# Four input units of the context's even mixer, moved into the change from the first block's second FFN to the even mixer

## The edit

The four "in" units of "ce" (96 matmuls of 128x256) move out of `even_pe` into a generator `context_in`, which `twin_pe` draws on: unit 0 ahead of the row sums, unit 1 behind them, units 2 and 3 behind `spread_rows`. The `busy` calls there (of 4, 6 and 6) go. ACT and DVE prepare the units that follow (`hi` and `lo`) in between their twin steps. For this the context is normed beside f1: its own copy `CXa` is loaded by POOL, squared at up 6 to 9, summed at up 11, spread at up 13, and its ten steps stand at up 12 to 21. `CX`, the residual, is loaded later. DVE folds the context beside the out units 2 to 5 of "e". "ce" then begins with `over_c`. The norm of f2 loses its place beside the input units: its `norm_sum` and `norm_turn` now stand in the v stage of "ce" (behind the second and fourth v unit), step 0 with the third v unit and steps 1 to 5 with the u units.

```diff
+        def context_in(e):
...
+            for m in range(4):
+                u, bi = u0 + m, 2 + m // 2
...
+                for k in range(8):
...
+                    e.matmul(b, h, CH[:, k, :], start=(k == 0), stop=False)
+                    e.matmul(b, h, CL[:, k, :], start=False, stop=False)
+                    mm = e.matmul(b, lo_, CH[:, k, :], start=False, stop=(k == 7))
...
+                yield m
...
         def twin_pe(e):
+            inputs = context_in(e)
+            next(inputs)
             claim(e, 1)
             e.wait_ge(*pool.of(("ss", "fin", 5)))
             row_sums(e, 1, ssq, True, False)
...
-            busy(e, 4, 0)
...
             bank[1] = (act, ("root", "fin"))
-            busy(e, 6, 0)
+            next(inputs)
             spread_rows(e, n_e)
-            busy(e, 6, 0)
+            run(inputs)
...
         def twin_act(e):
+            hi(e, base["ce", "in"] + 2)
...
+            hi(e, base["ce", "in"] + 3)
+            hi(e, base["e", "in"])
             for j in range(8):
                 norm_high(e, n_e, j)
+                if j == 1:
+                    hi(e, base["e", "in"] + 1)
...
         def even_pe(e, v, after_pair, early=lambda e, m: None, between=lambda: None, out_pair=lambda: None):
...
+            if t == L:
+                run(gemm(e, (tag, "in"), W_EVEN, 4, 8, lambda k: hn.hh[:, k, :t], lambda k: hn.hl[:, k, :t], h_of(hn), t, [0, 1, 2, 3],
+                         lambda m: (act, ("fu", tag, m)), pair=True, hn=hn, after_pair=after_pair))
...
+                if t == LC:
+                    early(e, q)
...
+            if t == LC:
+                fence(e, prev)
+            else:
+                context_in_act(e)
+            for m in range(4 if t == L else 0):
...
             for m in range(4):
                 lo(e, last_unit((tag, "u"), m, 8) + 2)
+                early(e, 8 + m)
...
-        CONTEXT = {-1: (0,), 1: (1,), 2: (2,), 3: (3,), 4: (4, 5), 5: (6,), 6: (7, 8), 7: (9,)}
+        CONTEXT = {("up", 12 + i): (i,) for i in range(10)}
...
-        SPREAD_IN = {0: (0,), 4: (1,), 5: (2,), 6: (3,), 7: (4, 5)}
+        SPREAD_IN = {6: (0,), 8: (1,), 9: (2,), 10: (3,), 11: (4, 5)}
...
+            def context(e, *key):
+                if key == ("up", 11):
+                    norm_sum(e, n_ce, 4)
+                if key == ("up", 13):
+                    norm_turn(e, n_ce, 4)
...
+            def second(e, q):
+                if q == 1:
+                    norm_sum(e, n_f2, 6)
+                if q == 3:
+                    norm_turn(e, n_f2, 6)
...
-            even_pe(e, v_c, lambda: norm_sum(e, n_f2, 6), early=lambda e, m: norm_turn(e, n_f2, 6) if m == 2 else None)
+            even_pe(e, v_c, None, early=second)
```

More of the change, by code:

```diff
@@ L1896, in twin_add, with context_in_act @@
                 e.tensor_tensor(sqg[:, :], sqg[:, :], pr[j % 2][:, :], ALU.add).then_inc(*pool.up(("sg", j)))
+        def context_in(e):
+            u0 = open_units(("ce", "in"), W_EVEN, 4)
+            for m in range(4):
+                u, bi = u0 + m, 2 + m // 2
+                b = BK[bi][:, 256 * (m % 2):256 * (m % 2) + 256]
+                if m % 2 == 0:
+                    claim(e, bi)
+                e.wait_ge(*act.of(("hi", u)))
+                e.wait_ge(*vec.of(("lo", u)))
+                for k in range(8):
+                    e.wait_ge(*vec.of(("h", "ce", k)))
+                    h, lo_ = wh[u % NH][:, k * 128:k * 128 + 128], wl[u % NH][:, k * 128:k * 128 + 128]
+                    e.matmul(b, h, CH[:, k, :], start=(k == 0), stop=False)
+                    e.matmul(b, h, CL[:, k, :], start=False, stop=False)
+                    mm = e.matmul(b, lo_, CH[:, k, :], start=False, stop=(k == 7))
+                mm.then_inc(*pe.up(("unit", u), (("ce", "in"), m)))
+                bank[bi] = (act, ("fu", "ce", m))
+                yield m
+        def context_in_act(e):
+            for i in range(2):
+                e.wait_ge(*pe.of((("ce", "in"), 2 * i + 1)))
+                e.activation(v_c.fT[:, 2 * i:2 * i + 2, :], BK[2 + i][:, :].rearrange("p (m c) -> p m c", m=2), ACT.Copy).then_inc(
+                    *act.up(("fu", "ce", 2 * i), ("fu", "ce", 2 * i + 1)))
         def twin_pe(e):
+            inputs = context_in(e)
+            next(inputs)
             claim(e, 1)
@@ L1949, in scaled @@
                                        op0=ALU.mult, op1=ALU.mult).then_inc(*vec.up(("xs", "e", j)))
-            scaled_and_low(scaled, lambda j: norm_low(e, n_e, j))
+            scaled(0)
+            scaled(1)
+            lo(e, base["e", "in"], False)
+            scaled(2)
+            scaled(3)
+            lo(e, base["e", "in"] + 1, False)
+            for j in range(8):
+                norm_low(e, n_e, j)
+                if j < 4:
+                    scaled(j + 4)
             norm_inverse(e, n_fin)
@@ L1971, in build @@
         n_f2 = norm("f2", X, L, HH, HL, 2, (3, 4), [], b=6)
-        n_ce = norm("ce", CX, LC, CH, CL, 4, (0, 1), [(vec, ("end", "s5"))], b=4)
+        n_ce = norm("ce", CXa, LC, CH, CL, 4, (0, 1), [], b=4)
         n_cf2 = norm("cf2", CX, LC, CH, CL, 4, (3, 4), [], b=4)
@@ L2140, in even_act @@
                     gate(g)
-            beside(e, -1)
             for m in range(8):
@@ L2149, in even_act, with fold @@
             end(act, tag)
+        def fold(e, v, g):
+            tag, t, half = v.tag, v.t, v.half
+            e.wait_ge(*act.of(("fu", tag, g)))
+            f = v.fT[:, g, :]
+            if g == 0:
+                e.memset(v.E[:, :, :], 0.0).then_inc(*vec.up())
+                e.memset(v.D[:, :, 0:1], 0.0).then_inc(*vec.up())
+            e.tensor_tensor(v.S[:, g, 1:half], f[:, 1:half], f[:, t - 1:half:-1], ALU.add).then_inc(*vec.up())
+            e.tensor_tensor(v.D[:, g, 1:half], f[:, 1:half], f[:, t - 1:half:-1], ALU.subtract).then_inc(*vec.up())
+            e.tensor_copy(v.S[:, g, 0:1], f[:, 0:1]).then_inc(*vec.up())
+            if g == 0:
+                e.wait_ge(*vec.now())
+            e.tensor_copy(v.E[:, g, 0:1], f[:, half:half + 1]).then_inc(*vec.up(("fold", tag, g)))
         def even_vec(e, v, early=lambda e, m: None, beside=lambda e, m: None):
             tag, t, nt, hn, half = v.tag, v.t, v.nt, v.hn, v.half
[L2154 to L2165, removed]
             def bias():
@@ L2197, in low @@
                 e.tensor_tensor(hn.hl[:, k, :t], src[:, :t], hn.hh[:, k, :t].bitcast(F), ALU.subtract).then_inc(*vec.up(("ml", tag, k)))
-            for m in range(4):
+            for m in range(4 if t == L else 0):
                 if m:
-                    fold(m - 1)
+                    fold(e, v, m - 1)
                 lo(e, last_unit((tag, "in"), m, 8) + 2)
                 early(e, m)
-                if m == 1 and t == L:
+                if m == 1:
                     bias()
-            fold(3)
+            if t == L:
+                fold(e, v, 3)
             for q in range(4):
@@ L2262, in even_vec @@
             need_mod(e, v.ms, 2)
-            beside(e, -1)
+            if t == LC:
+                e.wait_ge(*d_cx.of("residual"))
             for m in range(8):
@@ L2752, in scalar_program, with context @@
             norm_act(e, n_f1, 5)
-            ffn_act(e, f1)
-            twin_act(e)
[L2756 to L2765, removed]
+            def context(e, *key):
+                if key[0] == "up" and 6 <= key[1] < 10:
+                    for j in (2 * key[1] - 12, 2 * key[1] - 11):
+                        norm_square(e, n_ce, j, d_cx, "cx")
+                for i in CONTEXT.get(key, ()):
+                    norm_step_act(e, n_ce, 4, i)
+            ffn_act(e, f1, context)
+            twin_act(e)
+            even_act(e, v_x, "f1")
             even_act(e, v_c, "e", lambda e, m: [norm_step_act(e, n_f2, 6, i) for i in SPREAD_IN.get(m, ())],
@@ L2811, in gpsimd_program @@
             e.dma_start(dc[:, :], d["dftc"]).then_inc(*d_ev.up("even"))
+            e.dma_start(CXa[:, :, :], d["ctx"]).then_inc(*d_cx.up("cx"))
+            for j in range(1, 8):
+                norm_add(e, n_ce, j)
             twin_add(e)
             end(pool, "f1")
[L2814 to L2817, removed]
+            e.wait_ge(*pe.of(("ac", "e", 3)))
+            e.dma_start(CX[:, :, :], d["ctx"]).then_inc(*d_cx.up("residual"))
             for j in range(1, 8):
```

33 lines of the change are left out of this document (15 added, 18 removed).

## The computation

```python
# end of the first block
x = x + g2 * conv_ffn(h, ffn_w_up[1], ...)          # "f1", the second FFN
x = rms_norm(x) * final_norm_g
# layer 0 of the second block
h   = modulate(x,   norm1_g[0], sh1, sc1)            # rms norm, scale, shift: 512 x 1024
h_c = modulate(ctx, norm1_g[0], csh1, csc1)          # the same for the context: 256 x 1024
y   = even_mixer(h,   w_in, w_s, b_s, w_out)
y_c = even_mixer(h_c, w_in, w_s, b_s, w_out)
x = x + g1 * y
x = x + g2 * conv_ffn_2(modulate(x, norm2_g[0], sh2, sc2), ...)   # "f2"

def even_mixer(h, w_in, w_s, b_s, w_out):
    p = h @ w_in                          # 1024 -> 512 (f) + 512 (u) + 512 (v)
    a = real part of an fft of f over tokens and within 4 groups
    u, v = gelu(p[u]), gelu(p[v])
    b = u * (w_s @ rms_norm(v) + b_s)     # per group and chunk of 128 tokens
    return concat(a, b) @ w_out
```

## Where the time went without the edit

| | |
|---|---|
| three runs, median (lowest, highest) | 2823.46 us (2819.07, 2824.46) |
| profiled execution, its own time | 2819.14 us |
| its span in the profile | 2817.3 us |
| granted TensorE clock, mean | 0.999 |
| busy PE / DVE / ACT / POOL | 2790.8 / 1790.2 / 1100.7 / 444.0 us |

### Profiler output for the unedited kernel

One profiled execution on the slowest core, in us unless ns is written; L12 is line 12 of the kernel. 1 busy time (PEld: TensorE's weight loads), 2 busy tenths in 40 slices (PEclk: granted clock), 3 DMA queues, 4 the chain that ended last, 5 costly groups with the idle time before them and its releaser, 6 DMA issues.

```text
span 2817.3 us, 38185 instructions
## 1 busy us (share of the span) xinstructions
PE 2790.8 (99%) x15294; PEld 2336.1 (83%) x15294; DVE 1790.2 (64%) x2551; ACT 1100.7 (39%) x1559; POOL 444.0 (16%) x391
## 2 busy tenths in 40 slices
PE   8999999999999999999999999999999999999999
PEld 5778778788888888888888888889998887888887
DVE  6456456777667567777646797675775538554443
ACT  4233235333332443323445433234554448442322
POOL 0101111686562100000211100001002124100000
PEclk9999999999999999999999999999999999999999
DMA  7433232455648555454313465553553431132222
GB/s 313 145 136 131 101 120 99 144 190 194 218 158 275 185 172 179 158 189 157 120 68 131 151 202 191 203 172 127 180 180 120 163 116 36 61 105 97 98 97 83
DMA packets 124241, 420.12 MB, mean 149 GB/s; under 512 B 21920, under 2 KB 22432, under 8 KB 122400
## 3 DMA queue, kind: packets, MB, share of 16 engines
q1 hardware_dynamic: 102544, 373.15, 38.4%
q0 software_dynamic: 9520, 35.53, 3.8%
q10 hardware_dynamic: 12000, 9.01, 1.0%
HBM read 400.39 MB, written 19.86 MB: 149 GB/s over the span
## 4 chain that ended last, share of the span: by engine, by line
PE 94%; DVE 3%; ACT 1%; issue 1%; DMA 1%; POOL 0%; SPq 0%; ACTq 0%; DVEq 0%; POOLq 0%
PE bk L112 87%; PE turns L112 6%; PE turns L115 2%; DVE wl L121 1%; ACT wh L118 1%; DVE O L121 0%; DVE sp L121 0%; DMA X<-in_x_dram 0%; ACT tm L118 0%; DMA Ux<-U_d 0%; DVE tm L133 0%; DMA U_d<-tm 0%; ACT L118 0%; POOL pr L121 0%; DVE ctm L133 0%
## 5 line engine op out<-in xcount | busy, mean ns | idle before, releaser
L121 DVE TENSOR_TENSOR wl<-raw,wh 128x1024 fp32r<-128x1024 f32 x506 | 658.2, 1302 | 424.5 <-ACT wh L118 406.1
L112 PE MATMUL bk<-HH,wh 128*128 128x512 f32 x2048 | 802.6, 392 | 3.7 <-DVE wl L121 2.9
L112 PE MATMUL bk<-HH,wl 128*128 128x512 f32 x2048 | 798.0, 390 | 0.0
L112 PE MATMUL bk<-HL,wh 128*128 128x512 f32 x2048 | 787.4, 389 | 0.0
L118 ACT ACTIVATE wh<-raw 128x1024 fp32r<-128x1024 f32 x506 | 531.5, 1052 | 432.4 <-PE bk L112 428.2
L112 PEld LDWEIGHTS bk<-HH,wh 128*128 128x128 f32 x2048 | 384.9, 188 | 89.6 <-issue 6.1
L112 PEld LDWEIGHTS bk<-HL,wh 128*128 128x128 f32 x2048 | 384.9, 188 | 80.5 <-issue 1.0
L112 PEld LDWEIGHTS bk<-HH,wl 128*128 128x128 f32 x2048 | 384.8, 188 | 79.7
L124 DVE CUSTOM_DVE_ANT_0 ttr<-ar,cB 128x1024 f32<-128x1024 f32 x240 | 307.8, 1283 | 7.5 <-DMA ar<-in_ada_dram 0.3
L112 PE MATMUL bk<-gh,wh 128*128 128x512 f32 x704 | 274.2, 389 | 0.0
L112 PE MATMUL bk<-gh,wl 128*128 128x512 f32 x704 | 273.9, 389 | 0.0
(11 more groups left out here) (407 smaller groups left out, 3871.2 us busy)
## 6 DMA issues: line engine op xcount, KB each, us to landing
raw<-in_wts_dram SPq DMA_DIRECT2D x506, 512.0 KB, 3.5
ar<-in_ada_dram SPq DMA_DIRECT2D x176, 512.0 KB, 3.9
first<-in_adaK_dram SPq DMA_DIRECT2D x8, 1024.0 KB, 20.1
F_d<-CA POOLq DMA_DIRECT2D x8, 512.0 KB, 5.2
E_d<-stg ACTq DMA_DIRECT2D x16, 256.0 KB, 2.5
M_d<-K_d POOLq DMA_DIRECT2D x8, 512.0 KB, 10.4
EB<-E_d POOLq DMA_DIRECT2D x8, 512.0 KB, 5.6
EB<-M_d POOLq DMA_DIRECT2D x8, 512.0 KB, 7.3
```

Source lines behind the costliest of these rows:

```text
L112: return Nothing() if self.e is None else self.e.matmul(*a, **k)
L121: return Nothing() if self.e is None else self.e.tensor_tensor(*a, **k)
```

## Measured

Change in run time: +0.18%.

The changed kernel takes 2823.96 us in the median of 15 runs (2821.12 to 2832.5), the kernel before 2819.31 us in 15 runs beside them (2817.27 to 2824.81). The ratio is 1.0018, 95% interval [1.0011, 1.0024]: slower by about 5 us, 0.18%, between 3 and 7 (4.65 between the two medians). The forecast was +4.0 us, inside the 0.2% that it took for no change, and so is the result. The forecast's number, 2827.5, started from a median of before of three runs, 2823.46. Five of the 15 runs of before lie near 2824 and ten near 2819, and two of those three were of the upper group; on the median of 15 the forecast is 2823.3. The profiled execution of before, 2819.14, is an ordinary one by that median, and not the quickest of the three.

What follows compares the result with a forecast made beforehand. PE, busy 99% of the span, was taken to bound the kernel. +6.6 - 11.66 + 2.15 + 4.9 + 0.3 + 1.7 = +4.0 us, so 2827.5 us on the median; range 2819 to 2833.

Steps and rivals of the forecast that it cites:

- The units in the twin change: Between f1 and the mixer: four input units lengthen the 7.09 us stretch by 6.6 us, hiding about 5 of 11.66.
- The first wait: Start of "ce": PE waits at the third over_c for ACT, held by POOL's last f2 sum; +2.15 us.
- The second wait: Beside the u units: nine DVE rows of f2's norm delay unfold to u+19.2; +4.9 us, PE idle some 5 us.
- The removed 11.66: Context's input-unit stretch: 12.87 us less f2's sum and turn goes; with waits, out units start at T0+39.9 against T0+44.47.
- Beside f1: In f1: the context's norm adds DVE rows and ACT squares; +0.3 us for one late turn, 0 to 0.8.
- TensorE's clock: Behind the two new waits: the lower clock costs 0 to 1.7 us each; +1.7 taken, for the longer wait only.
- The first rival: Both waits bring the clock down, or DVE's chain is longer: +5.7 to +8.5 us, 2829 to 2832; chance 0.27.
- The sum: Whole kernel: all terms together give +4.0 us, 2827.5 us on the median; counted as no change.
- the likeliest band: Whole kernel's time: 2825 to 2829 us, with one slowed stretch; chance 0.55.
- The other side: Start of "ce" and u units: waits hidden, POOL ended before T0+1.4; 2818.7 us; chance 0.12 for -5.6 to 0.

Runs made afterwards that it cites:

- filled kernel: Changed kernel with 7 and 19 matmuls on a constant, results unread, put into PE's two new waits; 2820.79 us, ratio 1.0008 to the kernel before.
- kernel with both edits and the first steps sooner: Changed kernel with POOL's mark early, f2's sum, turn and steps beside the v units, and steps 1 and 2 one v unit sooner; 2815.81 us, ratio 0.9984.
- mark: Changed kernel with POOL's end mark of the latents' stage ahead of the sums of f2's norm; 2821.17 us, ratio 1.0006 to the kernel before.
- both: Changed kernel with POOL's end mark early and f2's norm sum, turn and steps 1 to 5 moved earlier, beside the v units; 2816.23 us, ratio 0.9988.
- three, steps: Changed kernel with three input units in the twin change, one at the start of "ce", f2's sum, turn and steps beside the v units; 2818.47 us, ratio 0.9994.
- three, early sum: Three input units in the twin change, steps beside the v units, f2's sum behind the third over_c, its turn behind the first v unit; 2817.03 us, ratio 0.9992.
- kernel with four units and the early sum: Changed kernel, four units in the twin change, POOL's mark early, f2's sum behind the third over_c, turn behind the first v unit; 2815.63 us, ratio 0.9984.
- steps: Changed kernel with f2's norm sum and turn one and two units earlier, steps 1 to 5 beside the v units; 2819.46 us, ratio 1.0002.

## Afterwards

### Why the prediction was right, step by step

- **The units in the twin change.** +6.6 forecast, +6.66 measured. PE has no wait there; what the units replace is the `busy` and 0.7 us of waits.
- **The first wait.** 2.15 forecast, 1.97 measured, PE going on at T0+3.47 for T0+3.5. That ACT's wait for POOL makes it, all but 0.58 us, was shown by moving the mark alone.
- **The second wait.** `unfold` at u+19.2 forecast, u+19.23 measured; PE idle "for some 5 us", 5.15; it waits there for a bank that `unfold` has to read out. That f2's nine rows on DVE make it was shown by moving them.
- **The removed 11.66.** With the waits but without the lower clock, T0 to the out units was put at 39.9; the filled kernel has 17.19 + 22.85 = 40.04.
- **Beside f1.** +0.3 forecast for one late turn. One late turn came, at 0.21, and f1 gave the context's sum and turn a place that the latents' mixer no longer needs: +1.2 with the late turn, and -0.90. The net is +0.3 as forecast, partly by luck, since the sum and the turn were taken to cost the same in both places.
- **TensorE's clock was mis-sized.** "I take one, +1.7" was the step that failed: both waits were followed by the lower level, and the filled kernel prices it at 3.25. The forecast gave the first wait nothing, by the row of 1.74 us that cost nothing. The first rival's mechanism, that both waits bring the clock down, happened; its longer waits did not come. Its terms add up to +5.7 to +8.35, and +5.7, the clock alone, lies within what the runs allow (3 to 7) just as +4.0 does. The traces decide for the rival here, and the times cannot.
- **The sum.** +4.0 forecast. The stages, f1 and what stands behind f2's start give 4.6 + 1.2 - 0.5 = +5.3 in the profile, the runs about +5. The second slowed stretch, 1.55 more than forecast, makes the difference, and the 0.5 behind f2's start, which the forecast did not have, hides part of it. The number 2827.5 was 3.5 too high, and 2823.96 lies below the likeliest band, 2825 to 2829, since the base of three runs was 4 too high; it is the difference that came out. The other side, that the waits are hidden, was wrong in the place that the prediction named: POOL ended 2.95 us behind T0.

### What to carry to other kernels

A block of work that is moved from one idle place to another also takes its cover away from the place it leaves: list what ended under it (here a POOL sum and nine DVE rows) before counting what it saves. A wait on "the end of a stage" should be cut down to what the waiter needs; moving POOL's mark by one loop gave back 3 of the 4.6 us that the stages had lost. And a short wait on TensorE can cost nearly twice its length: 1.97 us had 1.59 of slow rows behind it. It need not, as the next section shows, so look at the granted clock behind each wait instead of pricing it by its length.

### What the runs showed that I had not expected

The profiled execution of the changed kernel has a span of 2830.7 us, 13.4 over that of before, although the runs differ by 5; it is the slowest of its 15. 8.1 of the 13.4 lie ahead of f1's first matmul, in rows that the change doesn't touch. The windows view of the changed kernel:

```profile
20.00:60.00 40.00, 36.60 (x221) 25.90 (x221) 26.56 (x45) 16.56 (x24) 1.22 (x2) 0.87 0.71 279
915.00:940.00 25.00, 24.52 (x211) 22.33 (x211) 10.57 (x16) 13.84 (x22) 7.86 (x10) 0.86 0.64 210
```

That of the kernel with both edits and the first steps sooner, and that of the filled kernel:

```profile
20.00:60.00 40.00, 36.55 (x220) 25.84 (x220) 26.75 (x44) 16.78 (x25) 1.22 (x2) 0.87 0.70 279
```

```profile
20.00:60.00 40.00, 36.75 (x239) 27.27 (x239) 30.36 (x50) 16.66 (x23) 1.22 (x2) 1.00 0.76 300
```

From 20 to 60 us the same program text is granted 0.87 in some executions and 1.00 in others. PE's wait for `Ux` comes at 861.62 in the changed kernel and at 857.43 before, 4.2 us apart. At 924 the changed kernel's execution waits 0.48 us for a transfer and is granted 0.86 over the next stretch, which the one of before is not: the FFN's first HH behind it comes 7.0 us later than before (929.64 and 922.65). Of the twelve profiled executions, the three granted 0.87 from 20 to 60 us (changed; mark; both, sooner) took 4.3 to 8.5 us more than the median of their kernel, the nine others from 2.1 less to 2.3 more. Why the clock falls there in some executions is not shown. Such stretches are why small changes were read from the stages here, and not from the ends of two traces.

The length of a wait does not by itself tell what the clock does behind it. PE's wait at 497.51 us before, in rows that no edit touches, comes near 500 us in all twelve traces and is 1.87 to 1.91 us long. Over the 4.5 us behind it the granted clock was 0.62 in nine of them and 1.00 in three (both; three, steps; three, early sum). In the kernel with both edits, PE's timeline and the window behind the wait:

```profile
499.63 0.47 PE L112 MATMUL bk<-HH,wh 128*128 128x512 f32 x1 [1.90 <-DVE wl L121]
```

```profile
499.63:504.13 4.50, 4.50 (x20) 3.73 (x21) 4.12 (x13) 0.64 (x1) 0.00 (x0) 1.00 0.52 181
```

The wait for `Ux` reached 2.57 us in the kernel with four units and the early sum, and the clock behind it was 1.00. The first new wait, 1.97 us, was followed by 0.72 in both traces that have it unfilled (changed; steps). What decides between the two cases stays open.
